# The low part of the gated activations moved by 128 bytes in SBUF

### What is the reference?

```python
def _swiglu / swiglu(x, wg, wu, wd):
    return (jax.nn.silu(x @ wg) * (x @ wu)) @ wd     # FFN_DIM = 2816

# first block, per layer
h = h + mixer(rmsnorm(h))
h = h + _swiglu(_rmsnorm(h, ffn_norm[layer]), ffn_w_gu[layer], ffn_w_down[layer])
# second block, per layer
x = x + 0.5 * rms_norm(swiglu(rms_norm(x, ...), wg1, wu1, wd1), ...)
x = x + rms_norm(hybrid_mixer(rms_norm(x, ...), ...), ...)
x = x + 0.5 * rms_norm(swiglu(rms_norm(x, ...), wg2, wu2, wd2), ...)
```

### Which lines change?

Before act_lo is placed, the running offset is raised until it has xn_hi's remainder modulo 512, which is 128 bytes further. Everything laid out after act_lo also moves by 128 bytes; no instruction is added or taken away.

```diff
         act_hi, a_at = new("act_hi", [P, NFF * T1], F32R)
+        at[0] += (xn_at - at[0]) % 512
         act_lo, _ = new("act_lo", [P, NFF * T1], F32R)
         _, y_at = new("Y", [P, 48 * T1])
```

### What did one profiled run look like?

The page is one execution under the profiler, slowest core; times in us unless marked ns, Lnnn a source line. Parts: engine busy times, 40 slices in busy tenths (PEclk is TensorE's granted clock), DMA queues, the critical chain, the costliest instruction groups (busy, mean ns, idle before and its releaser), DMA issues.

```text
span 2050.3 us, 27867 instructions
## 1 busy us (share of the span) xinstructions
PE 2020.7 (99%) x11854; PEld 1772.1 (86%) x11854; DVE 1176.2 (57%) x1129; ACT 995.1 (49%) x1074; POOL 284.4 (14%) x196
## 2 busy tenths in 40 slices
PE   9899999999999999999999999999999999999998
PEld 8789999998999988888888878888888888878887
DVE  6854446756654455545566865546555555785553
ACT  6743434345544344445356564446445545655443
POOL 4023411403344110002100110001000210011000
PEclk9999999999999999999999999999999999999999
DMA  8245546543555555554543445554554554354552
GB/s 218 62 142 166 181 168 206 165 134 113 179 178 179 186 185 192 182 203 160 184 144 124 163 166 185 185 205 162 187 177 172 187 176 130 124 185 164 185 184 103
DMA packets 195154, 343.04 MB, mean 167 GB/s; under 512 B 14074, under 2 KB 97308, under 8 KB 194924
## 3 DMA queue, kind: packets, MB, share of 16 engines
q1 hardware_dynamic: 194412, 339.60, 49.8%
q0 software_dynamic: 368, 0.79, 0.2%
q10 hardware_dynamic: 272, 1.16, 0.2%
HBM read 340.48 MB, written 1.05 MB: 167 GB/s over the span
## 4 chain that ended last, share of the span: by engine, by line
PE 93%; DVE 2%; ACT 2%; DMA 2%; issue 1%; POOL 0%; SPq 0%; DVEq 0%; ACTq 0%
PE banks L529 18%; PE banks L532 18%; PE banks L530 18%; PE banks L373 7%; PE banks L374 6%; PE banks L375 6%; PE banks L424 5%; PE banks L1677 2%; PE banks L1678 2%; PE banks L1679 2%; PE banks L568 1%; DMA raw<-ffn_wg 1%; PE banks L1757 1%; PE banks L1759 1%; PE banks L1758 1%; ACT w_hi L347 1%
## 5 line engine op out<-in xcount | busy, mean ns | idle before, releaser
L366 DVE TENSOR_TENSOR w_lo<-raw,w_hi 128x2048 fp32r<-128x2048 f32 x310 | 732.6, 2365 | 550.7 <-ACT w_hi L347 550.3
L347 ACT ACTIVATE w_hi<-raw 128x2048 fp32r<-128x2048 f32 x315 | 602.2, 1913 | 683.6 <-DMA raw<-ffn_wd 152.1
L529 PE MATMUL banks<-w_hi,xn_hi 128*128 128x512 f32 x1208 | 477.5, 395 | 0.0
L530 PE MATMUL banks<-w_lo,xn_hi 128*128 128x512 f32 x1208 | 471.6, 390 | 0.0
L532 PE MATMUL banks<-w_hi,xn_lo 128*128 128x512 f32 x1208 | 466.5, 391 | 0.0
L532 PEld LDWEIGHTS banks<-w_hi,xn_lo 128*128 128x128 f32 x1208 | 227.2, 188 | 47.8
L529 PEld LDWEIGHTS banks<-w_hi,xn_hi 128*128 128x128 f32 x1208 | 227.8, 189 | 46.9 <-DVE xn_lo L480 1.3
L530 PEld LDWEIGHTS banks<-w_lo,xn_hi 128*128 128x128 f32 x1208 | 227.8, 189 | 44.8
L373 PE MATMUL banks<-xn_hi,w_hi 128*128 128x272 f32 (+1 forms) x720 | 209.4, 291 | 2.0 <-DVE xn_lo L480 2.0
L375 PE MATMUL banks<-xn_hi,w_lo 128*128 128x272 f32 (+1 forms) x720 | 208.0, 289 | 0.0
L374 PE MATMUL banks<-xn_lo,w_hi 128*128 128x272 f32 (+1 forms) x720 | 207.6, 288 | 0.0
(11 more groups left out here) (351 smaller groups left out, 3053.4 us busy)
## 6 DMA issues: line engine op xcount, KB each, us to landing
raw<-w_in SPq DMA_DIRECT2D x58, 1024.0 KB, 5.2
raw<-ffn_w_gu SPq DMA_DIRECT2D x44, 1024.0 KB, 5.1
raw<-ffn_wd SPq DMA_DIRECT2D x44, 1024.0 KB, 4.8
raw<-ffn_wg SPq DMA_DIRECT2D x40, 1024.0 KB, 5.1
raw<-ffn_wu SPq DMA_DIRECT2D x37, 1024.0 KB, 5.1
raw<-ret_w_in SPq DMA_DIRECT2D x24, 1024.0 KB, 5.2
raw<-ffn_w_down SPq DMA_DIRECT2D x22, 1024.0 KB, 4.8
raw<-ret_w_out SPq DMA_DIRECT2D x8, 1024.0 KB, 4.8
```

The costliest lines, as they stand in the source:

```text
L347: nc.scalar.activation(hi_of(n0), raw_of(n0), ACT.Copy).then_inc(S["x_hi" if n0 in EXTRA else "w_hi"], 1)
L366: nc.vector.tensor_tensor(lo_of(n0), raw_of(n0), hi_of(n0).bitcast(F32), ALU.subtract).then_inc(S["x_lo" if n0 in EXTRA else "w_lo"], 1)
L529: pe.matmul(ps[:, (b + n) * 512:(b + n + 1) * 512], xh, h, start=start, stop=False)
L530: pe.matmul(ps[:, (b + n) * 512:(b + n + 1) * 512], xh, o, start=False, stop=False)
```

### What were the times without the change?

| | |
|---|---|
| median of 3 runs | 2052.49 us (2052.09 to 2054.57) |
| the profiled execution | 2052.39 us, span 2050.3 us |
| TensorE matmuls busy | 2020.7 us, 99% |
| TensorE weight loads busy | 1772.1 us, 86% (beside the matmuls) |
| DVE busy | 1176.2 us, 57% |
| ScalarE busy | 995.1 us, 49% |
| DMA | 343.04 MB, 167 GB/s |
| the chain that ended last | PE 93%, DVE 2%, ACT 2%, DMA 2% |

### What was expected?

The prediction took TensorE to bound the kernel, busy 2020.7 of 2050.3 us. A gain of 5.3 us less losses of 0.8 made 4.5 us, hence 2048.0 us from 2052.5, range 2045.5 to 2053.3.

### Faster or slower?

The kernel needs nearly the same time, 0.17% less.

| | before | after |
|---|---|---|
| median of 22 runs each | 2052.53 us (2051.31 to 2054.57) | 2049.11 us (2046.91 to 2051.79) |
| ratio | | 0.9983, 95% interval 0.9977 to 0.9989 |
| the profiled execution | 2052.39 us, span 2050.3 us | 2049.69 us, span 2047.8 us |

The account below looks back on a forecast made before the run.

Parts of the forecast that it names:

- TensorE bounds the kernel: TensorE is busy 2020.7 of 2050.3 us, never idle ahead of these matmuls; nanoseconds between them reach the end almost in full.
- The 512-column matmuls that load act: Second block's down projections: if act_lo's 384-byte offset costs 5 ns a matmul, 176 groups x 0.03 us give 5.3 us back.
- The twin it was compared with: Output projection, same six matmuls in the same order: 1.36 us, 227 ns each, against 1.39 us, 232 ns, in down projections.
- The cost is spread over all six matmuls of a group: Second block's down projections: doubt that phase is the cause; then time stays 2052.5 us; chance of the same time 0.45.
- The losses are 0.8 us: Loss set against the 5.3 us gain, for act streamed in the first block and reads of the moved Y region.
- losses of about 1.5 and at most about 1 us: First block's streamed act: 528 matmuls lose 3 ns each, about 1.5 us; Y region (y_split, hi_x, lo_x): at most about 1.
- the slow case: Phase 384 costs y_split, hi_x and mo 12 ns on some 600 matmuls, no gain on act: 2060 us; chance of slower 0.07.

### Why was the prediction right, and which term it sized too small?

The prediction forecast 2048.0 us with a range of 2045.5 to 2053.3, and 2049.11 us was measured against 2052.53. In what follows act is silu(x @ wg) * (x @ wu), kept as a high and a low part, act_hi and act_lo.

*TensorE bounds the kernel, so nanoseconds between its matmuls reach the end.* Right. TensorE's busy time fell by 4.3 us (2020.7 to 2016.4), the median by 3.4 us, and no other engine's busy time changed by more than 0.9 us.

*The 512-column matmuls that load act are spaced 232 ns because act_lo lies 384 bytes off the weights, modulo 512, and return to 227 ns.* Right, and this is the main cause of the measured outcome: over 1040 distances from start to start they went from 232.4 to 227.0 ns, 5.6 us in all, where 5.3 had been forecast. With act_lo alone moved, and all behind it kept at its old phase, the kernel took 2048.55 us against 2052.77 for the kernel before. With only what lies behind act_lo moved it took 2054.29 us, and act stayed at 232.5 ns. With the whole layout moved by 128 bytes, all distances kept, it took 2051.73 us and act stayed at 232.4 ns. So neither the absolute address nor the neighbours' move brought the gain, but the distance between the operand that is loaded and the one that is streamed. The twin it was compared with, the output projection that loads mo_hi and mo_lo (the second block's activations ahead of it, laid out in three parts), was said to lie wholly at the phase of the weights; a third of it lay 256 bytes off. The comparison held all the same, as that third was spaced 227.0 ns like the rest.

*The cost is spread over all six matmuls of a group, though only two load act_lo, which speaks against the phase.* This was given as the reason why nothing might change. The spread is real and does not speak against it: moving act_lo alone took the groups that load act_hi from 397 and 394 ns to 392 and 389. Averaged by kind of step within a group of six, the distances of the kernel before lie between 230.6 and 235.3 ns, the widest between the two matmuls that load act_lo, and after the change between 226.5 and 227.4. The weight loads themselves hardly changed, act_lo's from 188.5 to 187.7 ns. What hands the delay on to the other matmuls, no run shows.

*The losses are 0.8 us.* This is the term that was sized too small. The prediction had named losses of about 1.5 and at most about 1 us, and took 0.8 of them without working that out. They measured 2.6 us. Streaming act_hi and act_lo through loaded weights in the first block cost 1.34 us, forecast as 1.5: 1.16 in the gated layer with 256 columns (117.8 to 120.0 ns) and 0.18 in the one with 272 (124.8 to 125.2 ns). Streaming an extra weight slot that lies in the Y region, behind act_lo, cost 0.7 us (226.7 to 232.9 ns). mo cost 0.6 us, nearly all of it in the third that lies there (227.0 to 232.4 ns); the sum had left mo out and named it only for the slow case. y_split, 256-column activations in the Y region, had been feared too and stayed at 117.7 to 117.8 ns: its slices start 1088 bytes apart, so they lie at all multiples of 64 bytes, before the move and after it. With losses of 2.6 us the sum is 5.6 - 2.6 = 3.0 us, and 3.4 us (2.3 to 4.7) were measured.

*Slower, up to 2060 us, if phase 384 hurts y_split, the extra slot and mo by 12 ns on 600 matmuls, with no gain on act.* The runs show 6 ns, on the 120 matmuls of the extra slot and on the third of mo's, and nothing on y_split; the gain on act came. The 12 ns had no source in its rows either, which show 5 ns a matmul for act.

The Trainium skill, in "SBUF — State Buffer", section "SBUF: two separate sides", says that among the engines only the port pair shared by DVE and GpSimd causes contention and that TensorE never waits on anyone. The Trainium skill, in "TensorE: Matmul & The Clock Gate", section "Step-by-step: what each phase is for", gives TensorE two independent read ports, one for the streamed and one for the loaded operand. Read as "the two reads cannot disturb each other", that would have made this change worth nothing, 2052.5 us. The traces differ from that reading: the same stream of matmuls is spaced 227.0 or 232.4 ns by nothing but the distance between the two addresses. No run here shows whether the two reads meet in the memory, at the ports or elsewhere; that stays open.

### What carries over to other kernels?

Where TensorE's chain is dense and 512 fp32r columns are streamed, as in the second block here, lay out every large tile that it reads so that loaded and streamed slices lie a multiple of 256 bytes apart; it costs a few hundred bytes of padding and no instruction. It is the slices that count: where they start 1088 bytes apart, as in y_split, no place of the tile brings them all to one distance. Look for it in the trace by comparing the start-to-start distance of matmuls of one shape and order over different tiles: a group that is some nanoseconds wider than its twin, with no wait in it, may differ only in its address. Before padding a tile, list what is allocated behind it, for a shift that mends one tile can spoil the next ones; pad to keep them where they were.

### What did the runs show of the hardware that was not expected?

With fp32r operands, 128x128 loaded and 512 columns streamed, start to start by act_lo's distance: 0 bytes 227.0 ns, 64 bytes 231.1, 128 bytes 232.4, 256 bytes 227.0, 384 bytes 232.4. The figures for 64 and 128 bytes come from one execution each. act_hi stood at 0 in all of them, so two of six matmuls were off. In the extra weight slot, where all matmuls are off by 384 after the change, it is 232.9, and at 256, before it, 226.7. So having all of the matmuls off, and not two of six, hardly made it worse.

With 256 columns streamed the sign is the other way: in the first block's second gated layer, where the slices start 1024 bytes apart, act needs 120.0 ns with act_lo at 0 and 256, 117.8 at 64, 128 and 384 (act_hi at 0 in all of them). xn_hi and xn_lo, both at 0 and read in the same form by the same layer, need 120.0 ns in both kernels. The timeline of the kernel before, and under it that of after, in the first block:

```profile
736.04 0.28 PE L375 MATMUL banks<-act_hi,w_lo 128*128 128x256 f32 x1
...
738.16 0.28 PE L375 MATMUL banks<-act_hi,w_lo 128*128 128x256 f32 x1
```

```profile
736.04 0.28 PE L375 MATMUL banks<-act_lo,w_hi 128*128 128x256 f32 x1
...
738.20 0.28 PE L375 MATMUL banks<-act_lo,w_hi 128*128 128x256 f32 x1
```

Eighteen matmuls take 2.12 and 2.16 us. Why a shorter stream likes the offset that the longer one pays for, no run shows. By these spacings a kernel whose matmuls all stream 256 columns in this way would lose by this change.
